# W_conv_out wholly in fp32r parts, two convolution taps on GpSimd, and an earlier merge, in a hybrid decoder block

## The edit

The last four pieces of W_conv_out are no longer `whole`: they are split into fp32r parts like the others, and both halves of y are split too (before only the first). The second and third tap run on GpSimd, as a product and an addition each. `merge(0)` and the split of its result now stand ahead of the weights' parts in their steps, and the sigmoids have other steps.

```diff
 def whole(p):
     if CONVP <= p < YC:
         return PLAN[p - CONVP][0] in ("C", "v")
-    return YC + PPC <= p < YA
+    return False

-SIGMOID_AT = {YC + 1: 0, YC + 2: 1, YC + 3: 2, YC + 5: 3}
+SIGMOID_AT = {YC + 1: 0, YC + 3: 1, YC + 4: 2, YC + 6: 3}

+        def y_halves(c):
+            q, at = (g_lo, N) if c == 0 else (g_hi, 0)
+            return q[:, at:at + N], q[:, N - at:2 * N - at]

         # GpSimd
+            for m in range(KT):
+                u, y = cv[:, m % 2, 0, :], y32[:, m * P:(m + 1) * P]
+                part = cv[:, m % 2, 1, 0:P]
+                pool.wait_ge(tap0_done, m + 1)
+                for k in (1, 2):
+                    if 2 * m + k > 1:
+                        pool.wait_ge(tapped, 2 * m + k - 1)
+                    nc.gpsimd.tensor_scalar(part, u[:, k:k + P], vec[:, T_TAP + 3 * m + k:T_TAP + 3 * m + k + 1], None,
+                                            ALU.mult).then_inc(tap_scaled, 1)
+                    pool.wait_ge(tap_scaled, 2 * m + k)
+                    nc.gpsimd.tensor_tensor(y, y, part, ALU.add).then_inc(tapped, 1)

         # TensorE, W_conv_out
                 k0 = 4 * kk + 2 * j
-                if kk == 0:
-                    if i == 0:
-                        pe.wait_ge(y_split, 1)
-                    panel_piece(YC + i, k0, [((3, 6)[c], 1)], KT,
-                                lambda k, b: (g_lo[:, N + k * P:N + (k + 1) * P], g_lo[:, k * P:(k + 1) * P]))
-                    continue
-                raw_w = raw_piece(YC + i)
-                whole_products(YC + i, [(bank[:, (3, 6)[c], :], y32[:, k * P:(k + 1) * P],
-                                         raw_w[:, (k - k0) * N:(k - k0 + 1) * N], k == 0, k == KT - 1)
-                                        for k in (k0, k0 + 1)])
+                if c == 0 and j == 0:
+                    pe.wait_ge(y_split, kk + 1)
+                panel_piece(YC + i, k0, [((3, 6)[c], 1)], KT, y_parts)

         # ScalarE
-            def conv_hi():
-                act.wait_ge(y_ready, 1)
-                nc.scalar.activation(g_lo[:, N:2 * N], y32[:, 0:N], ACT.Copy).then_inc(y_hi, 1)
+            def conv_hi(c):
+                act.wait_ge(y_ready, c + 1)
+                if c:
+                    act.wait_ge(y_split, 1)
+                nc.scalar.activation(y_halves(c)[0], y32[:, c * N:(c + 1) * N], ACT.Copy).then_inc(y_hi, 1)
...
+                if p == YA + PPC + 2:
+                    merged_hi(0)
                 split_hi(p + AHEAD)
...
-                if p - 2 in B_MULT_AT and B_MULT_AT[p - 2] == 0:
-                    conv_hi()
+                if p - 2 in B_MULT_AT:
+                    conv_hi(B_MULT_AT[p - 2])
...
-                if p == YA + PPC + 2:
-                    merged_hi(0)

         # VectorE
                 dve.wait_ge(multiplied, AT["v", m] + 1)
+                if m >= 2:
+                    dve.wait_ge(tapped, 2 * (m - 1))
...
-            def conv_taps(m):
-                u, y = cv[:, m % 2, 0, :], y32[:, m * P:(m + 1) * P]
-                dve.wait_ge(tap0_done, m + 1)
-                for k in (1, 2):
-                    settle(nc.vector.scalar_tensor_tensor(
-                        out=y, in0=u[:, k:k + P], scalar=vec[:, T_TAP + 3 * m + k:T_TAP + 3 * m + k + 1], in1=y,
-                        op0=ALU.mult, op1=ALU.add))
...
             def times_b(c):
                 dve.wait_ge(b_turned, c + 1)
+                dve.wait_ge(tapped, 8 * (c + 1))
...
-            def conv_lo():
+            def conv_lo(c):
...
+                if p == YA + PPC:
+                    merge(0)
+                if p == YA + PPC + 3:
+                    merged_lo(0)
...
                 weights(p)
...
-                if p - 2 in CONV_AT:
-                    conv_taps(CONV_AT[p - 2])
...
-                if p - 4 in B_MULT_AT and B_MULT_AT[p - 4] == 0:
-                    conv_lo()
+                if p - 4 in B_MULT_AT:
+                    conv_lo(B_MULT_AT[p - 4])
                 attention(p)
...
-                if p == YA + PPC:
-                    merge(0)
-                if p == YA + PPC + 2:
-                    merged_lo(0)
```

More of the change, by code:

```diff
@@ L246, in block_program @@
         u_made, tap0_done, y_ready = sem("u_made"), sem("tap0_done"), sem("y_ready")
+        tap_scaled, tapped = sem("tap_scaled"), sem("tapped")
         b_read, b_turned = sem("b_read"), sem("b_turned")
@@ L586, in _, with y_parts @@
                     channels(p, kind, i)
+            def y_parts(k, b):
+                hi, lo = y_halves(k // 4)
+                at = k % 4 * P
+                return hi[:, at:at + P], lo[:, at:at + P]
             for i in range(2 * PPC):
@@ L1179, in conv_u @@
                 dve.wait_ge(multiplied, AT["v", m] + 1)
+                if m >= 2:
+                    dve.wait_ge(tapped, 2 * (m - 1))
                 settle(nc.vector.tensor_tensor(v, bank[:, 3, 0:CONV], rs2[:, :], ALU.mult))
                 nc.vector.tensor_tensor(u, bank[:, 2, 0:CONV], v, ALU.mult).then_inc(u_made, 1)
-            def conv_taps(m):
-                u, y = cv[:, m % 2, 0, :], y32[:, m * P:(m + 1) * P]
-                dve.wait_ge(tap0_done, m + 1)
-                for k in (1, 2):
-                    settle(nc.vector.scalar_tensor_tensor(
-                        out=y, in0=u[:, k:k + P], scalar=vec[:, T_TAP + 3 * m + k:T_TAP + 3 * m + k + 1], in1=y,
-                        op0=ALU.mult, op1=ALU.add))
             def times_b(c):
                 dve.wait_ge(b_turned, c + 1)
+                dve.wait_ge(tapped, 8 * (c + 1))
                 y = y32[:, c * N:(c + 1) * N]
                 nc.vector.tensor_tensor(y, bank[:, 6, :], y, ALU.mult).then_inc(y_ready, 1)
-            def conv_lo():
-                dve.wait_ge(y_hi, 1)
-                nc.vector.tensor_tensor(g_lo[:, 0:N], y32[:, 0:N], g_lo[:, N:2 * N].bitcast(F32), ALU.subtract)\
+            def conv_lo(c):
+                dve.wait_ge(y_hi, c + 1)
+                hi, lo = y_halves(c)
+                nc.vector.tensor_tensor(lo, y32[:, c * N:(c + 1) * N], hi.bitcast(F32), ALU.subtract)\
                   .then_inc(y_split, 1)
```

## The program it belongs to

```
x = x + 1/2 * swiglu(rms_norm(x))                        # D = 1024, hidden width 2816
h = rms_norm(x);  B, C, v_c, q, k, v = split(h @ w_in)
y_conv = (B * causal_depthwise_conv3(C * v_c)) @ w_conv_out
y_attn = sliding_window_attention(q, k, v) @ w_attn_out  # window 128, 16 heads, 2 kv heads, sinks
g = sigmoid(h @ w_branch_gate + b)
x = x + (g[0] * y_conv + g[1] * y_attn) @ w_out
x = x + 1/2 * swiglu(rms_norm(x))
```

## Baseline

| | |
|---|---|
| median of 3 runs | 424.98 us (423.67 to 425.0) |
| profiled execution | 423.76 us, span 422.0 us on the slowest core |
| TensorE matmuls, busy | 414.3 us, 98% of the span |
| VectorE, busy | 307.9 us, 73% |
| ScalarE, busy | 275.8 us, 65% |
| GpSimd, busy | 0.7 us |
| granted TensorE clock | 0.999 to 1.000 of full speed on all cores |

### Profiler output for the unedited kernel

The page is one execution under the profiler, slowest core; times in us unless marked ns, Lnnn a source line. Parts: engine busy times, 40 slices in busy tenths (PEclk is TensorE's granted clock), DMA queues, the critical chain, the costliest instruction groups (busy, mean ns, idle before and its releaser), DMA issues.

```text
span 422.0 us, 5710 instructions; the slowest of 8 cores (420.5 to 422.0 us)
## 1 busy us (share of the span) xinstructions
PE 414.3 (98%) x2029; PEld 344.0 (82%) x2029; DVE 307.9 (73%) x439; ACT 275.8 (65%) x403; POOL 0.7 (0%) x5
## 2 busy tenths in 40 slices
PE   7989999999999999999999999999999999999996
PEld 5778888888888888888898988987587888888885
DVE  2849555555555545644887799798899999999992
ACT  4758445544544443546976877778678998888870
POOL 0000000000000000000000000000000000000000
PEclk9999999999999999999999999999999999999999
DMA  8999999856567565475999999999999999999800
GB/s 218 324 341 336 338 315 339 285 179 171 179 193 223 182 199 200 146 224 151 316 276 328 321 323 289 278 345 335 323 332 334 344 327 301 343 339 343 262 25 25
DMA packets 30988, 112.34 MB, mean 266 GB/s; under 512 B 3568, under 2 KB 3568, under 8 KB 30960
## 3 DMA queue, kind: packets, MB, share of 16 engines
q1 hardware_dynamic: 30528, 110.90, 81.2%
q10 hardware_dynamic: 432, 1.08, 1.1%
HBM read 111.44 MB, written 0.52 MB: 265 GB/s over the span
## 4 chain that ended last, share of the span: by engine, by line
PE 79%; ACT 5%; DVE 5%; DMA 5%; issue 2%; SPq 2%; ACTq 0%; DVEq 0%
PE bank L365 23%; PE bank L366 23%; PE bank L369 23%; PE bank L388 6%; DMA raw<-w_slabs 5%; PE bank L402 3%; ACT w_hi L674 2%; DVE w_lo L987 2%; SPq L343 1%; PE bank L534 1%; ACT h L788 0%; ACT prob L869 0%; PE bank L510 0%; ACT prob L856 0%; DVE g_lo L1116 0%
## 5 line engine op out<-in xcount | busy, mean ns | idle before, releaser
L987 DVE TENSOR_TENSOR w_lo<-raw,w_hi 128x1024 fp32r<-128x1024 f32 x156 | 187.1, 1219 | 40.6 <-ACT w_hi L674 39.0
L674 ACT ACTIVATE w_hi<-raw 128x1024 fp32r<-128x1024 f32 x152 | 159.7, 1060 | 83.8 <-PE bank L369 82.3
L365 PE MATMUL bank<-w_hi,h 128*128 128x512 f32 (+1 forms) x344 | 135.4, 395 | 2.3 <-ACT w_hi L674 1.3
L366 PE MATMUL bank<-w_hi,h 128*128 128x512 f32 (+1 forms) x344 | 132.2, 386 | 0.0
L369 PE MATMUL bank<-w_lo,h 128*128 128x512 f32 (+1 forms) x344 | 96.5, 385 | 0.0
L365 PEld LDWEIGHTS bank<-w_hi,h 128*128 128x128 f32 x344 | 64.9, 189 | 15.5 <-DVE hid L1052 1.6
L369 PEld LDWEIGHTS bank<-w_lo,h 128*128 128x128 f32 x344 | 63.5, 188 | 13.7 <-DVE w_lo L987 0.4
L366 PEld LDWEIGHTS bank<-w_hi,h 128*128 128x128 f32 x344 | 64.9, 189 | 11.8
L366 PE MATMUL bank<-w_hi,g_lo 128*128 128x512 f32 x172 | 67.0, 389 | 0.0
L365 PE MATMUL bank<-w_hi,g_hi 128*128 128x512 f32 x164 | 64.8, 395 | 0.0
L369 PE MATMUL bank<-w_lo,g_hi 128*128 128x512 f32 x164 | 46.9, 389 | 0.0
(11 more groups left out here) (127 smaller groups left out, 270.1 us busy)
## 6 DMA issues: line engine op xcount, KB each, us to landing
raw<-w_slabs SPq DMA_DIRECT2D x168, 512.0 KB, 9.4
g_land<-w_slabs SPq DMA_DIRECT2D x24, 512.0 KB, 11.8
h_land<-w_slabs SPq DMA_DIRECT2D x10, 512.0 KB, 9.2
raw<-w_pieces SPq DMA_DIRECT2D x3, 768.0 KB, 9.7
x<-x_rows SPq DMA_DIRECT2D x2, 512.0 KB, 18.0
x<-biases ACTq DMA_DIRECT2D x2, 512.0 KB, 9.4
raw<-first SPq DMA_DIRECT2D x2, 384.0 KB, 3.9
out<-x SPq DMA_DIRECT2D x2, 256.0 KB, 2.0
```

The costliest lines, as they stand in the source:

```text
L365: pe.matmul(dst, hi, w_hi[:, slot, cols], start=first, stop=False)
L366: pe.matmul(dst, lo, w_hi[:, slot, cols], start=False, stop=False)
L674: nc.scalar.activation(w_hi[:, ring(p), :], raw_piece(p), ACT.Copy).then_inc(hi_made, 1)
L987: nc.vector.tensor_tensor(lo, raw_piece(p), hi, ALU.subtract).then_inc(lo_made, 1)
```

## Forecast, written ahead of the run

TensorE was taken to bound the kernel, VectorE nearly as full. VectorE's 5.2 us more, less 0.65 for taps and about 3 of idle time, delays the addition about 1.3 us: 425.0 + 1.2 = 426.2 us, between 424.0 and 427.6.

## On the chip

Run time went up by 0.6%.

The changed kernel takes 426.75 us (median of 9 runs) against 424.98 us for the kernel before; the quotient of these medians is 1.0042, and the ratio on record is 1.006, with a 95% interval of 1.0044 to 1.0077. A second comparison gave 427.51 against 424.3 us, ratio 1.008 (1.0063 to 1.0097). Both intervals lie above 1, so it is slower.

A forecast was written before the change was run, and what follows sets the result against it.

The forecast's parts named there:

- 5.2 us of new work for VectorE: Between about 290 and 322 us: four subtractions and one more y split add 5.2 us to VectorE.
- 0.65 for the moved taps: Taps taken off VectorE, 0.73 us per block, nearly all before 287 us: only about 0.65 us moves its start forward.
- 3 of idle time: VectorE's stretches between 282 and 330 us: its idle time absorbs about 3 us of the remaining 4.5 us.
- 1.3 and then 1.2: VectorE reaches the residual addition at L1085 about 1.3 us later; the end is put at 425.0 + 1.2 = 426.2 us.
- 1.35 us off TensorE: Second half of W_conv_out: 16 matmul records of 6.87 us become four fp32r pieces of 5.5 us, 1.35 us less.
- GpSimd's taps to be hidden: Taps moved to GpSimd: taken to be hidden, with no time of their own in the sum.
- TensorE's gain would go into waits for the merge, the y split and the addition to x: Before TensorE's turn of the new x: its gain is spent waiting for these three, and the later end stays.
- What the forecast put at nothing: Early merge and moved sigmoids: no cost in the sum; the earlier merge appears only as help towards 423.0 us.

## Afterwards

### Why the prediction was right, and which step of it was wrong

The main cause: in the stage around W_conv_out VectorE, not TensorE, sets the pace once four more weight pieces have to be split there. With the four pieces put back to plain float32 alone, the stage (from TensorE's last turn of the probabilities to its first turn of the new x, on one core) took 37.42 us instead of 39.48; it took 36.51 before the change. That is 2.06 of the 2.97 us lost. The next 0.66 us came from the taps on GpSimd: with these put back on VectorE as well the stage took 36.76 us and the kernel 424.28 us against 424.3 for the kernel before. Nothing of the loss remained in the time, and 0.25 us in the stage.

- **Direction and size.** The forecast was 426.2 us, slower by 1.2; measured were 426.75 (ratio 1.006), and 427.51 against 424.3 in a second comparison. The direction was right, the size too small. The forecast's own terms (5.2 us of new work for VectorE, less 0.65 for the moved taps, less 3 of idle time) give about 1.5 us, and it went on with 1.3 and then 1.2; the stage lost 2.97. That 426.2 came out so near to 426.75 is in part luck: in that comparison the kernel before took 424.98 us, in later ones 424.06 and 424.3.
- **What TensorE saves.** The forecast took 1.35 us off TensorE, for fp32r products in place of plain float32. This held: the four pieces went from 6.87 to 5.58 us.
- **What VectorE gains in work.** The forecast put 5.2 us more on VectorE, of which its idle time takes about 3, so that some 2.2 show. The sum held, with both terms somewhat smaller. From its product with B to its addition to x VectorE took 35.91 us in the changed kernel and 33.85 with the pieces whole again. Its busy time there was 35.74 against 31.05 us, 4.69 more, and its idle time 0.17 against 2.80 us, 2.63 less; the difference, 2.06 us, is what the splits cost.
- **What the moved taps bring: the failed step.** The forecast credited VectorE with an earlier start of 0.65 us for the taps that left it, and took GpSimd's taps to be hidden. Instead the product with B started 0.74 us later after the turn (2.83 us, against 2.09 in the kernel before), because VectorE stood idle for 1.07 us until GpSimd's last tap was done. With the last block's taps left out, the product came only 0.30 us earlier than in the kernel before (1.79 us), since VectorE then still waited 0.89 us for ScalarE's rounded part: so even with no wait for GpSimd less than half of the credit was there. With all taps on VectorE the stage took 38.76 us, 0.72 less than the changed kernel. So the taps on GpSimd were a net loss.
- **Why GpSimd was late.** Its two taps of the last block took 4.7 us where VectorE's pair had taken 0.73. On core 0 the product of a tap took 0.60 to 0.61 us in seven of sixteen cases. In the nine others, 1.07 to 2.51 us, it overlaps one of VectorE's subtractions for the weights, which read two SBUF tensors, and ends 0.39 to 0.48 us behind it: the 2.07 us product began at 284.70, the subtraction ran from 285.08 to 286.29, and the product ended at 286.77. Of the seven short products three also meet such a subtraction, but only for their last 0.05 to 0.27 us, and one ran wholly beside VectorE subtractions that read one tensor from PSUM and one from SBUF (244.81 to 245.42) and took 0.61. The Trainium skill, "SBUF — State Buffer", section "SBUF: two separate sides", says that VectorE and GpSimd share one pair of ports, that a VectorE instruction with two SBUF inputs and a GpSimd instruction exclude each other, and that the one that comes second "fully blocks". The trace agrees that they exclude each other: 0.61 us alone, 2.07 us beside the subtraction. Which of the two came first it does not show by its starts, since this product's record begins 0.38 us ahead of the subtraction's. An estimate from the rows: at 1.10 us for an undisturbed tap (233.50 to 234.60) the two taps would have been done by about 286.9, before VectorE's subtraction ahead of the product with B ended at 288.42, and there would have been no wait. No run took the subtraction away from a tap, so that it is the cause is read from these overlaps and not shown by an experiment.
- **Where the end is decided.** The forecast said that TensorE's gain would go into waits for the merge, the y split and the addition to x. This held, but it named the smaller ones: they are 0.53, 0.29 and 0.17 us, and 0.59 for the split of the merged rows. The largest, 2.46 us, is for the split probabilities, which stand in VectorE's queue behind the late product, the gate and one added weight split. With the merge moved back behind the weights' parts the waits changed (1.7 us for the merge) and the stage did not, 39.49 us. It is VectorE's queue that counts, not the place at which TensorE meets it.
- **What the forecast put at nothing.** With pieces and taps put back, the early merge and the moved sigmoids still cost 0.25 us of the stage. The trace puts it at the merge, which waits 0.34 us for TensorE there and for nothing in the kernel before; no run moved the merge or the sigmoids alone from that state. In the changed kernel, where VectorE comes to the merge later, the merge's place cost nothing (39.48 against 39.49 us).
- **What stays open.** With the last block's taps left out the stage lost 1.04 us, and the median of the eight cores' spans fell by about as much, but the kernel's time, 426.66 us, does not show it.

### What to carry to other kernels

Before work is moved from a nearly full TensorE to an engine that prepares its operands, sum that engine's work over the stage from its first to its last hard dependence. Here 4.7 us of added VectorE work met 2.6 us of idle time, the stage grew by the other 2.1, and the 1.3 us saved on TensorE went into waits. Work taken off an engine gives time only where the engine would not have waited anyway; look at what the next instruction behind it waits for. And a helper engine's latency counts at its last result: price it beside the traffic that runs at the same time, not at its shortest row.

### What the runs showed of the hardware that was not expected

After TensorE's wait for the split probabilities, 2.46 to 2.48 us on all eight cores of the changed kernel, its granted clock fell to the lower level (1.2 GHz) on five of them and not on the three others; the 0.7 us wait of the kernel before left it at 1.00 in this stage. The stretches of core 4 of the changed kernel:

```profile
291.00:293.60 2.60, 0.15 (x1) 0.00 (x0) 2.60 (x5) 2.57 (x4) 0.00 (x0) 1.00 1.01 329
293.60:295.60 2.00, 1.97 (x7) 1.58 (x8) 2.00 (x2) 1.98 (x4) 0.00 (x0) 0.77 0.99 324
295.60:298.00 2.40, 2.40 (x7) 1.90 (x6) 2.40 (x4) 1.66 (x3) 0.00 (x0) 0.50 1.00 312
298.00:300.00 2.00, 2.00 (x10) 1.57 (x9) 1.94 (x3) 1.81 (x3) 0.00 (x0) 0.98 1.04 350
```

The column before the last two is the granted clock: 0.50 from 295.6 to 298 us. It cost nothing: turn to turn this core took 39.47 us (285.93 to 325.40) and core 0, at 1.00 throughout the stage, 39.48. Core 4 merely waited less for VectorE later, which is one more sign that VectorE sets the end here.

VectorE seems to lose time beside GpSimd too, if less. Its subtraction for the weights took 1.30 us instead of 1.21 to 1.23 in the three cases on core 0 in which an addition of GpSimd (0.41 us) still had 0.2 us to run when it began; with 0.07 us to run (286.85 to 287.26) it took 1.23. One of the three on VectorE's timeline, core 0 of the changed kernel:

```profile
258.51 1.30 DVE L1006 TENSOR_TENSOR w_lo<-raw,w_hi 128x1024 fp32r<-128x1024 f32 x1 [0.82 <-ACT w_hi L690]
```

GpSimd's addition there ran from 258.31 to 258.72 us.
